# Masks and sink columns added by TensorE in the attentions with sinks

### What is the reference?

```python
def mixer_a(x, w_qkv, b_qkv, sinks, w_o, b_o, cos, sin):
    qkv = x @ w_qkv + b_qkv
    q = apply_rope(qkv[..., :nq].reshape(B, S, A_HEADS, HEAD_DIM), cos, sin)
    k = apply_rope(...)                       # 4 key heads, each for 4 query heads
    v = qkv[..., nq + nkv:].reshape(B, S, A_KV_HEADS, HEAD_DIM)
    o, _ = block_attention(q, k, v, WIN_BLK, A_WINDOW - 1, True, sinks)
    return o.reshape(B, S, nq).astype(x.dtype) @ w_o + b_o

def block_attention(q, k, v, blk, n_back, with_prev, sink=None):
    s = einsum(q, k) * (dh ** -0.5)
    s = jnp.where(ok[None, :, None, None], s, NEG)     # ok: 0 <= t_q - t_k <= n_back
    m = jnp.maximum(s.max(-1), sk)                     # sk: the head's sink
    p = jnp.exp(s - m[..., None])
    l = p.sum(-1) + jnp.exp(sk - m)
    return einsum(p, v) / l
```

### What was edited?

In `spread` with sinks, TensorE writes the head's sink into two columns of the score bank (a float32 product of the identity with the sink column), adds the mask to the bank with a product of the identity and the rounded masks, and accumulates the scores on top. VectorE then only takes two minima from the bank (`tensor_reduce`), and ScalarE reads the bank itself for the exponential, so the bank is held until the exponential is done. The scaling of the first 128 columns goes to GpSimd for every odd head. The second row tile of the late query product moves into the first two steps of the stage; its high and low weight splits of the next weights are asked for by name. The score banks are S, S, then L and S in turn. The loads of the positions move from SyncE's queue to GpSimd's. In the other attentions the order of some weight splits, low parts and output pieces is changed.

```diff
+        mask_r = nc.alloc_sbuf_tensor_at("mask_r", [P, 3 * P], F32R, offset=dn_off + 4 * 3584)
+        ident_r = nc.alloc_sbuf_tensor_at("ident_r", [P, P], F32R, offset=dn_off + 4 * (3584 + 3 * P))
...
-            st = add("spread", ..., qb=SB if fill else QB,
+            st = add("spread", ..., qb=(SB + SB + (LB + SB) * 3 if units[0]["sink"] else SB) if fill else QB,
...
+            for i, u in enumerate(units):
+                u["by_act"] = not u["sink"] or i % 2 == 0
+                u["mask_in"] = bool(u["sink"])
+                n["sc"] += u["by_act"]
+                u["sc"] = n["sc"]
...
+                add("mask_rows")
+                n["mask"] += 1
                 late = linear(lhs, a_cols(1), NW, "bias", tk=tk, c=1, v=vv, inn=n["inn"])
-                late["until"], ok = 5, (dev, n["dev"])
+                late["kind"], late["span"], w1 = "fill", (-1, 0, 2), late["w"] + 1
+                ok = (dev, n["dev"])
+                part(late, 0, 5)
                 turn(tks[0], k_ok, kT)
+                part(late, 5, 7)
                 turn(tks[1], q_ok, qT[:, 0:4], by=BY)
                 first = (turn_done, n["turn"])
-                part(late, 5, 16)
+                part(late, 7, 8)
+                add("high_ahead", w=w1)
+                for half in range(2):
+                    add("low_ahead", w=w1, half=half)
...
-                att = spread(units, [v_ok], first, to[0], 3, 5, 400, late=True, needs={8: (turn_done, n["turn"])},
-                             ropes={3: rope_in}, turns={5: turn_in}, lows={18: (n["w"] + 1, (0,))},
+                att = spread(units, [v_ok], first, to[0], 3, 5, 400, fill=[late], late=True,
+                             needs={8: (turn_done, n["turn"])}, ropes={3: rope_in}, turns={6: turn_in}, lows={18: (n["w"] + 1, (0,))},
...
-                                             splits={0: (w1, (0,)), 1: (w1, (1,)), 3: (w1 + 1, (0,)), 8: (w1 + 1, (1,)),
+                                             splits={1: (w1, (0,)), 2: (w1, (1,)), 4: (w1 + 1, (0,)), 8: (w1 + 1, (1,)),
...
-                att["rest"] = [(1, 1, 0, 4), (0, 0, 6, 8), (0, 1, 6, 8), (1, 0, 4, 8), (1, 1, 4, 6), None, (1, 1, 6, 8)]
+                att["rest"] = [(0, 0, 6, 8), (0, 1, 6, 8), (1, 1, 0, 4), (1, 0, 4, 8), (1, 1, 4, 6), None, (1, 1, 6, 8)]
...
-                to = [both]
+                both["low_after"], to = True, [both]
...
-            for t_, pos in enumerate((positions, positions_2)):
-                sp.dma_start(rope_pos[:, t_, :], ...).then_inc(loaded, 16)
...
+            for t_, pos in enumerate((positions, positions_2)):
+                pool.dma_start(rope_pos[:, t_, :], ...).then_inc(loaded, 16)
...
+                        if not u["by_act"]:                                  # GpSimd
+                            q = slice(u["ps"], u["ps"] + P)
+                            step.did(pool.tensor_scalar(smflat[:, q], smflat[:, q], rl[:, k % 4, 0:1], None, ALU.mult))
...
+                        name = st["qb"][i % len(st["qb"])]                    # ScalarE, exps
                         for row, q in enumerate(u["exp"]):
-                            ins = act.activation(smflat[:, q], smflat[:, q], ACT.Exp, ...)
+                            src = banks[name][:, 1 + q.start - u["ends"]:1 + q.stop - u["ends"]] if u["mask_in"] else smflat[:, q]
+                            ins = act.activation(smflat[:, q], src, ACT.Exp, ...)
...
+                        if not u["by_act"]:                                  # ScalarE, scales
+                            return
...
+                elif st["kind"] == "mask_rows":                               # VectorE
+                    dve.tensor_copy(mask_r[:, 0:P], masks[:, 1, P:SEQ])
+                    dve.tensor_copy(mask_r[:, P:3 * P], masks[:, 1, :])
+                    dve.tensor_copy(ident_r[:, :], ident[:, :]).then_inc(mask_done, 1)
...
-                        if u["sink"]:                                        # VectorE, maxima
+                        if u["sink"] and not u["mask_in"]:
...
+                        if u["mask_in"]:
+                            for row, (c0, c1) in enumerate(((1, P + 2), (P + 2, 3 * P + 3))):
+                                dve.tensor_reduce(out=nb[:, k % 4, row:row + 1], in_=banks[name][:, c0:c1], axis=AX.X,
+                                                  op=ALU.min).then_inc(ttr_done, 1)
+                            return
...
+                        for w, name in enumerate(names):                      # TensorE, scores_of_two
+                            if U[i + w]["mask_in"]:
+                                j, h = U[i + w]["sink"]
+                                pe.matmul(banks[name][:, 1:3 * P + 3:3 * P + 1], ident[:, :], sk[:, j, h:h + 1].to_broadcast([P, 2]),
+                                          start=True, stop=True)
+                                pe.matmul(banks[name][:, 2:3 * P + 2], ident_r[:, :], mask_r[:, :], start=True, stop=False)
...
-                                mm = pe.matmul(banks[name][:, c0:c0 + nk], qq, kk, start=True, stop=True)
+                                if U[i + w]["mask_in"]:
+                                    mm = pe.matmul(banks[name][:, 2 + c0:2 + c0 + nk], qq, kk, start=False, stop=(row == 1))
+                                else:
+                                    mm = pe.matmul(banks[name][:, c0:c0 + nk], qq, kk, start=True, stop=True)
...
+                                    if U[i + w]["mask_in"]:
+                                        held[name] = (p_done, at["p"] + i + w + 1)
```

More of the change, by code:

```diff
@@ L216, in build @@
         const_done = sem("const_done")
+        mask_done = sem("mask_done")
         part_done = sem("part_done")
@@ L237, in build @@
         hi_by_pool = set()
-        n = dict(lin=0, part=0, w=0, d=0, aev=0, dev=0, tp=0, sg=0, turn=0, rope=0, seg=0, unit=0, pv=0, o=0, stat=0, ffn=0, gb=0,
+        n = dict(lin=0, part=0, w=0, d=0, aev=0, dev=0, tp=0, sg=0, turn=0, rope=0, mask=0, seg=0, unit=0, pv=0, o=0, stat=0, ffn=0, gb=0,
                  xr=0, h=0, ttr=0, p=0, sc=0, sc2=0, pt=0, pta=0, nb=0, rel=0, conv=0, hga=0, hgd=0, hgp=0, sel=0, inn=0, gs=0)
@@ L469, in across @@
         def across(dst, per, place, at):
-            st = dict(dst=dst, per=per, place=place, at=at, sg=n["sg"], late_low=False)
+            st = dict(dst=dst, per=per, place=place, at=at, sg=n["sg"], late_low=False, low_after=False)
             n["sg"] += len(dst)
@@ L532, in spread @@
             last_of = sorted(values)[1::2]
-            st = add("spread", units=units, ready=ready, first=first, to=to, lag=lag, lead=lead, fill=fill, qb=SB if fill else QB,
+            st = add("spread", units=units, ready=ready, first=first, to=to, lag=lag, lead=lead, fill=fill,
+                     qb=(SB + SB + (LB + SB) * 3 if units[0]["sink"] else SB) if fill else QB,
                      values=values, late=late, needs=needs or {}, ropes=ropes or {}, turns=turns or {}, pool_highs=pool_highs or {},
@@ L552, in spread @@
                     n["tp"] += T
-            for q in ("p", "sc", "sc2", "pt", "unit"):
+            for i, u in enumerate(units):
[3 more added lines that the diff above has]
+                u["sc"] = n["sc"]
+            for q in ("p", "sc2", "pt", "unit"):
                 n[q] += len(units)
@@ L1154, in _ @@
             load_x(0)
-            for t_, pos in enumerate((positions, positions_2)):
-                sp.dma_start(rope_pos[:, t_, :], pos[0].rearrange("(t p) -> p t", p=P), allow_slow_non_contiguous=True) \
-                  .then_inc(loaded, 16)
             load_upto(0)
@@ L1217, in _ @@
             pool.memset(zeros[:, :], 0.0).then_inc(const_done, 1)
+            for t_, pos in enumerate((positions, positions_2)):
+                pool.dma_start(rope_pos[:, t_, :], pos[0].rearrange("(t p) -> p t", p=P), allow_slow_non_contiguous=True) \
+                    .then_inc(loaded, 16)
             pool.iota(dist[:, :], pattern=[[-1, SEQ]], base=P, channel_multiplier=1).then_inc(const_done, 1)
@@ L1525, in exps @@
                         act.wait_ge(ttr_done, at["ttr"] + T * (i + 1))
+                        name = st["qb"][i % len(st["qb"])]
                         for row, q in enumerate(u["exp"]):
-                            ins = act.activation(smflat[:, q], smflat[:, q], ACT.Exp, bias=nb[:, k % 4, row:row + 1], scale=-1.0,
+                            src = banks[name][:, 1 + q.start - u["ends"]:1 + q.stop - u["ends"]] if u["mask_in"] else smflat[:, q]
+                            ins = act.activation(smflat[:, q], src, ACT.Exp, bias=nb[:, k % 4, row:row + 1], scale=-1.0,
                                                  accum_out=ls[:, k % 4, row:row + 1])
@@ L2283, in _ @@
                             pair_maxima(i)
-                        if 2 <= i <= len(J) and (i - 1) % to["per"] == 0:
+                        due = 2 <= i <= len(J) and (i - 1) % to["per"] == 0
+                        if due and not to["low_after"]:
```

(9 more changed lines are left out.)

### What did one profiled run look like?

One profiled execution on the slowest core, in us unless ns is written; L12 is line 12 of the kernel. 1 busy time (PEld: TensorE's weight loads), 2 busy tenths in 40 slices (PEclk: granted clock), 3 DMA queues, 4 the chain that ended last, 5 costly groups with the idle time before them and its releaser, 6 DMA issues.

```text
span 2396.9 us, 31700 instructions
## 1 busy us (share of the span) xinstructions
PE 2360.8 (98%) x12768; PEld 1981.7 (83%) x12768; DVE 1634.6 (68%) x2282; ACT 1138.1 (47%) x1523; POOL 219.9 (9%) x238
## 2 busy tenths in 40 slices
PE   7999999999999999999999999999999999999999
PEld 5788888887888778886888888888888888988887
DVE  7766755557667576677776777777676577687664
ACT  5544345554433544335444455464444365574442
POOL 2310002011000220003100100100100001001000
PEclk9999999999999999999999999999999999999999
DMA  6466344435553455533754344444854344445652
GB/s 250 143 201 210 141 176 141 141 141 176 204 200 141 176 189 205 208 141 106 263 205 164 137 176 164 153 179 146 281 192 177 121 162 158 172 176 186 226 174 90
DMA packets 259071, 418.95 MB, mean 175 GB/s; under 512 B 11984, under 2 KB 149200, under 8 KB 258928
## 3 DMA queue, kind: packets, MB, share of 16 engines
q1 hardware_dynamic: 254064, 400.15, 47.3%
q0 software_dynamic: 4864, 16.80, 2.2%
HBM read 415.86 MB, written 1.05 MB: 174 GB/s over the span
## 4 chain that ended last, share of the span: by engine, by line
PE 89%; DVE 5%; ACT 3%; DMA 2%; issue 1%; POOL 0%; SPq 0%; DVEq 0%; ACTq 0%
PE bank_L L2614 19%; PE bank_L L2630 16%; PE bank_S L3040 8%; PE bank_T L3005 7%; PE bank_O L3040 7%; PE bank_L L3005 7%; PE bank_L L2611 4%; PE bank_T L3010 4%; PE bank_L L3010 4%; PE bank_S L2630 1%; PE bank_O L2614 1%; PE bank_S L2614 1%; DVE wlo L1761 1%; PE bank_T L2581 1%; PE bank_T L2569 1%
## 5 line engine op out<-in xcount | busy, mean ns | idle before, releaser
L1761 DVE TENSOR_TENSOR wlo<-raw,whi 128x2048 fp32r<-128x2048 f32 x316 | 716.1, 2286 | 121.6 <-ACT whi L1334 121.2
L1334 ACT ACTIVATE whi<-raw 128x2048 fp32r<-128x2048 f32 x290 | 542.7, 1894 | 63.3 <-DMA raw<-in_a_w_o 14.3
L2614 PE MATMUL bank_L<-whi,xt 128*128 128x512 f32 (+2 forms) x1616 | 492.0, 387 | 0.9 <-DVE wlo L1761 0.8
L2630 PE MATMUL bank_L<-whi,xt 128*128 128x512 f32 x1152 | 358.9, 393 | 1.2 <-DVE xt L1775 0.5
L2614 PEld LDWEIGHTS bank_L<-whi,xt 128*128 128x128 f32 x1616 | 293.9, 188 | 57.9 <-issue 2.8
L2614 PE MATMUL bank_L<-wlo,xt 128*128 128x512 f32 (+2 forms) x808 | 309.0, 382 | 0.0
L1633 ACT ACTIVATE tok<-tok 128x256 f32<-128x256 f32 x96 | 40.1, 417 | 448.5 <-DVE tok L2320 448.5
L2630 PEld LDWEIGHTS bank_L<-whi,xt 128*128 128x128 f32 x1152 | 213.2, 188 | 46.5 <-issue 2.5
L2630 PE MATMUL bank_L<-wlo,xt 128*128 128x512 f32 x576 | 224.7, 390 | 0.0
L3005 PE MATMUL bank_T<-xt,whi 128*128 128x512 f32 x768 | 192.3, 392 | 0.0
L3005 PE MATMUL bank_L<-xt,whi 128*128 128x512 f32 x768 | 191.7, 392 | 0.0
(11 more groups left out here) (385 smaller groups left out, 3802.1 us busy)
## 6 DMA issues: line engine op xcount, KB each, us to landing
raw<-in_w_gate_up SPq DMA_DIRECT2D x176, 512.0 KB, 5.7
raw<-in_w_in SPq DMA_DIRECT2D x72, 1024.0 KB, 6.9
draw<-in_w_down SPq DMA_DIRECT2D x44, 1024.0 KB, 6.0
raw<-in_ffn_w_up SPq DMA_DIRECT2D x88, 512.0 KB, 5.7
raw<-in_b_w_qkv SPq DMA_DIRECT2D x36, 1024.0 KB, 7.0
draw<-in_ffn_w_down SPq DMA_DIRECT2D x22, 1024.0 KB, 6.1
raw<-in_w_lift SPq DMA_DIRECT2D x16, 1024.0 KB, 6.4
raw<-in_a_w_qkv SPq DMA_DIRECT2D x12, 1024.0 KB, 8.2
```

Source lines behind the costliest of these rows:

```text
L1334: act.activation(wide(whi, w, nkc, ncols)[:, ks, :], wide(raw, w, nkc, ncols)[:, ks, :], ACT.Copy) \
L1761: dve.tensor_tensor(wide(wlo, w, nkc, ncols)[:, ks, :], wide(raw, w, nkc, ncols)[:, ks, :], wide(whi, w, nkc, ncols)[:, ks, :].bitcast(F32 ...
L2614: mm = pe.matmul(banks[name][:, 0:st["ncols"]], xx[:, kk, t * P:(t + 1) * P], ww[:, kk, :], start=(kk == 0 and q == 0), stop=(kk == nkc - ...
L2630: mm = pe.matmul(banks[bank][:, :], xx[:, k, t * P:(t + 1) * P], ww[:, k, :], start=(k == 0 and q == 0), stop=(k == KC - 1 and q == 2))
```

### What were the times without the change?

| What | Value |
|---|---|
| Time, median of 3 runs | 2398.31 us (2397.48 to 2399.54) |
| The profiled execution: its own time, its span | 2398.96 us, 2396.9 us |
| Busy: PE, PEld, DVE, ACT, POOL | 98%, 83%, 68%, 47%, 9% of the span |
| Mean granted clock of TensorE | 0.997 |
| Chain that ended last, by engine | PE 89%, DVE 5%, ACT 3%, DMA 2%, issue 1% |
| Attention of layer 0 on TensorE (50.6 to 83.5 us): sum of its waits | 7.0 us |
| Attention of layer 3 on TensorE (1104.6 to 1137.9 us): sum of its waits | 5.1 us |
| Granted clock from 56 to 95 us; from 44 to 56 us | 0.96; 1.00 |

### What was expected?

VectorE was taken to bound the attentions with sinks, TensorE after the change; 16.5 us gained, 10.5 paid, 4 left idle, 0.8 at the start and about 0.5 elsewhere gave 2394.7 us, between 2388.5 and 2400.5.

### Faster or slower?

Change in run time: +0.3%.

The changed kernel takes 2406.23 us (median of 8 runs, 2404.11 to 2410.92), the kernel before beside it 2399.68 us (8 runs). The ratio is 1.003, with a 95% interval of 1.0021 to 1.0039: slower by 0.3%, 6.55 us. The profiled execution has a span of 2404.4 us, 7.5 us longer than that of before.

The account below looks back on a forecast made before the run.

Parts of the forecast that it names:

- VectorE sets the pace, and TensorE becomes the limit at about 3.3 us a pair: Attentions with sinks: VectorE's sink copy and two minima per head set the pace; changed, a pair needs about 3.3 us of TensorE.
- A head costs 0.30 to 0.35 us on TensorE: Attentions with sinks: mask product about 0.17 us plus sink product 0.13 to 0.18, so 10 to 11 us over 32 heads.
- 24 query products of 5.5 us cover the 2.15 us wait: First steps of the attentions with sinks: moved query products fill TensorE's wait, leaving 1.5 to 2.5 us idle per layer.
- 16 to 17 us are to be had, the lowered clock included: Layers 0 and 3: TensorE idle 7.0 and 5.1 us, plus lowered-clock loss of 1.5 and about 3 us.
- 0.8 us won at the start: Kernel start: 0.9 us of position loads leave the queue ahead of the first weights, worth about 0.8 us.
- 0.5 us won in the other attentions: The attentions other than the two with sinks: a gain of about 0.5 us.
- The sum itself: Whole kernel: 16.5 gained, 10.5 paid, 4 left idle, 0.8 at the start, about 0.5 elsewhere: 3 to 4 us faster.
- The strongest way to the other side: Float32 sink products cost 0.4 us each and held banks stall scores, adding 8 and 3 us: 2405 us; slower by over 0.2%: 0.16.

### Why was the prediction wrong?

The forecast was 2394.7 us, 3 to 4 us faster, with a range to 2400.5; measured was 2406.23, 6.55 us slower than before.

**The main cause: an order at the head of the attentions with sinks.** The change makes a part of the query product wait inside the attention, and asks for the high weight parts by name, behind the two turns. ScalarE rounds the weights to their high parts, and VectorE takes the low parts from what is left. Behind the turns ScalarE makes them 3.6 to 3.9 us later than VectorE could use them; VectorE's low parts and first minima follow; TensorE waits 2.2 and 2.1 us in the two layers for the exponentials that free the score banks, and soon after runs some 6 us at half the clock (granted 0.50, from 61 to 67 us in layer 0 and from 1115 to 1121 in layer 3). Moving that one request ahead of the turns took the time from 2406.23 to 2396.24 us, 10.0 us, more than the whole loss. TensorE's waits in each of the two attentions fell with it from 3.9 to 2.0 us, 1.9 of the 4.9 us that a layer gains; the rest, about 3 us, went with the stretch at the lower clock.

The idea that gives the change its name is a loss as well: with the weight request ahead of the turns and the position loads back on SyncE's queue, masks and sinks on TensorE cost 3.95 us (2393.55 against 2389.60 with them left on VectorE). What the change gains in these attentions comes from its other parts.

The time from the last transposes ahead of the attention to the first behind its output product, on TensorE in each trace, splits the change:

| Kernel | Layer 0, from the first turn | Layer 3, from the transposes of its input |
|---|---|---|
| before | 61.80 us | 78.84 us |
| changed | 65.47 | 82.01 |
| changed, high parts ahead of the turns | 60.55 | 77.12 |
| the same, positions back | 60.55 | 77.13 |
| the same, masks and sinks on VectorE | 58.56 | 74.99 |

Read upwards per layer: the query product inside the stage, GpSimd's share of the scaling and the bank order together gain 3.2 and 3.9 us (what each is worth was not tried); the masks and sinks on TensorE cost 2.0 and 2.1; the late high parts cost 4.9 and 4.9.

**Point by point.**

- VectorE sets the pace, and TensorE becomes the limit at about 3.3 us a pair: right. Measured 3.26 us a pair, with no wait of TensorE in the later pairs; before, two pairs took 6.38 us (67.75 to 74.13), 3.19 each, and with the other parts of the change in and the masks left on VectorE, VectorE took 3.34 a pair.

```profile
67.75 0.93 PE L2846 MATMUL bank_L<-arena 64*128 64x128 f32 x8
...
74.13 0.93 PE L2846 MATMUL bank_L<-arena 64*128 64x128 f32 x8
```

- A head costs 0.30 to 0.35 us on TensorE: too low. The mask product was put at 0.17 us, 384 columns at the rate of long runs of 512; it takes 0.26 in the sequence of small products. The sink product was put at 0.13 to 0.18 by an estimate that named no row, and takes 0.14. The sum is 0.40 us a head, 12.8 us for 32 heads in place of 10.5. Nor is it paid in full, as the forecast had it: without the products the two layers were 4.1 us quicker.
- 24 query products of 5.5 us cover the 2.15 us wait, with 1.5 to 2.5 us of idle left per layer: this is the step that failed. The products do run there, but the minima come so late that TensorE waits again: 2.20, 0.66, 0.28, 0.33 and 0.39 us in layer 0, 3.9 in all, and 3.9 in layer 3. The forecast saw that VectorE would be busy with weight splits at that point. It did not follow where ScalarE's half of those splits had gone. With the high parts early the idle is 2.0 us in each layer, as forecast.
- 16 to 17 us are to be had, the lowered clock included: the clock's part was counted as won. It stayed, since the wait in front of it stayed: granted 0.50 from 61 to 67 us in the changed kernel, 1.00 there with the high parts early.
- 0.8 us won at the start, where the position loads leave SyncE's queue: wrong in sign. Issued by GpSimd they land at 10.47 us in place of 6.15, and VectorE's first low parts and TensorE's products wait behind them. With the positions put back the time falls by 2.7 us (2396.24 to 2393.55, with the high parts early in both); moved alone in the kernel before they cost 1.8 us, with an interval that reaches zero.
- 0.5 us won in the other attentions: too low, by the two traces. TensorE comes through layers 1 and 2 1.6 and 1.2 us sooner than before.
- The sum itself: with the high parts early the two attentions are 1.2 and 1.7 us quicker than before (61.80 to 60.55 and 78.84 to 77.12), 3.0 in all, where 16.5 gained, 10.5 paid and 4 left idle make 2.0. That is close by luck. Without the products the gain is 7.1 us and not 12.5, and the products take 4.1 of it and not 10.5.
- The strongest way to the other side named sink products of 0.4 us and banks held until the exponential, together 2405 us. The time came close to that for other reasons: the sink products cost 0.14 us, and the held banks cost a wait only because the minima were late. With the high parts early that wait of 2.2 us is gone, though the banks are held until the exponential as before.

On the positions the Trainium skill, "DMA: Bandwidth & Descriptors", section "Specifications", gives about 1 us to the first byte for a DMA issued by GpSimd and about 0.6 for one issued by SyncE. The direction agrees with the trace; the size does not: from the end of the second issue to VectorE's first use there are 6.4 us by GpSimd (4.03 to 10.47) and 4.0 by SyncE (2.17 to 6.15), and the measurement decides. In the changed kernel two pieces of the weights, 1024 KB each, are issued ahead of the positions; whether the positions wait behind them was not tried.

What stays open: why the pieces of the first weights land up to 3 us apart between executions of kernels with the same issue order (fourth piece taken up at 20.18, 20.96, 23.38 and 23.43 us in four traces). The size of the start's share, 1 to 4 us, is uncertain for that reason. Nor does a run show why some executions of the changed kernel spend less time at the lower clock than others (mean granted clock 0.994 to 0.999, 2410.92 to 2404.11 us).

### What carries over to other kernels?

When work moves between engines, follow every stage that was reordered along with it on each engine's own list, not only the stage that gives the change its name: here one request behind two turns was worth 10 us, the named move 4. Price work that is put on an engine by place: here the products cost 2.5 us up to the third pair of layer 0, where TensorE had other work to do, and no more behind it, where a pair takes VectorE with the masks as long as TensorE with the products (3.2 to 3.3 us). A small load that heads a chain can cost more by landing late (2.7 us in one pair of runs, 1.8 in another whose interval reaches zero) than the 0.9 us that it takes in the queue ahead of the large ones.

### What did the runs show of the hardware?

In layer 0 a wait of 2.2 us on TensorE, ended at 58.33 us, was followed by a granted clock of 0.50 (1.2 GHz) from 61 to 67 us; without that wait the same stretch ran at 1.00 (2.4 GHz), 46 product records against 24. A rounded product of 384 columns took 0.26 us from start to start between small products with other weights, against 0.23 us for 512 columns in a long run (36 in 8.43 us): the shorter one was the dearer.
